# Decoder block on one core: mixer stages reordered and split finer, top-k over 136 candidate sums, chosen keys decoded four units at a time

**Profile.** How to read it: one execution, slowest core, us unless ns; L and a number is a source line. 1 busy time by engine, 2 the same in 40 slices (tenths; PEclk the granted TensorE clock), 3 DMA queues, 4 the chain that set the end, 5 groups by cost and what they waited for, 6 DMA issues and landing times.

```text
span 1730.0 us, 19612 instructions
## 1 busy us (share of the span) xinstructions
PE 1386.5 (80%) x5086; PEld 920.0 (53%) x5086; DVE 1271.2 (73%) x3009; ACT 265.8 (15%) x665; POOL 636.5 (37%) x553
## 2 busy tenths in 40 slices
PE   1678697779966669988948998975989888889883
PEld 0345454557855547555625655643656555556551
DVE  5682343686889987787786787886877877878866
ACT  2022322222123321110100101101101101001101
POOL 0000000000010005557554555574365565566662
PEclk9887888989989999999978999997999999999997
DMA  9950020013443117999999999999999999999995
GB/s 373 359 229 0 0 110 30 32 62 110 134 152 116 67 67 301 381 387 411 389 347 401 377 410 379 375 392 371 408 367 376 405 380 370 409 376 389 409 376 215
DMA packets 140817, 486.23 MB, mean 281 GB/s; under 512 B 15072, under 2 KB 25056, under 8 KB 140384
## 3 DMA queue, kind: packets, MB, share of 16 engines
q0 software_dynamic: 73728, 268.47, 39.5%
q1 hardware_dynamic: 57328, 205.13, 30.6%
q10 hardware_dynamic: 9712, 12.06, 2.0%
HBM read 473.02 MB, written 12.58 MB: 281 GB/s over the span
## 4 chain that ended last, share of the span: by engine, by line
DVE 26%; DMA 24%; PE 18%; issue 18%; POOL 7%; DVEq 3%; ACT 2%; SPq 2%; POOLq 0%; ACTq 0%
DMA work<-in_down,staged 19%; PE mm L1313 6%; POOL work L571 5%; DVE work L1176 5%; PE mm L1408 4%; PE mm L1361 3%; DVE W L1167 3%; DVE W L1166 2%; DMA wring<-in_w_ada 2%; DMA wring<-in_down_tiles 2%; DVE wring L861 2%; DVE x_sb L1190 1%; PE mm L1455 1%; PE att_ps L1424 1%; DVE W L1190 1%
## 5 line engine op out<-in xcount | busy, mean ns | idle before, releaser
L1455 PE MATMUL mm<-h2T,wring 128*128 128x256 f32 x2048 | 467.1, 382 | 46.4 <-DMA wring<-in_down_tiles 46.4
L1455 PEld LDWEIGHTS mm<-h2T,wring 128*128 128x128 f32 x2048 | 392.1, 192 | 155.0 <-issue 83.1
L1176 DVE CUSTOM_DVE_ANT_0 work<-work,x_sb 128x1024 bf16<-128x1024 f32 x256 | 306.9, 1223 | 117.7 <-DMA work<-in_down,staged 116.6
L571 POOL DMA_INDIRECT work<-in_down,staged x256 | 291.0, 1137 | 267.7 <-DVE work L1176 186.2
L571 POOL DMA_INDIRECT work<-in_up,staged x256 | 311.1, 1215 | 172.7 <-DVE x_sb L1190 96.8
L1466 PE MATMUL sc<-h2T,work 128*128 128x512 f32 x256 | 139.3, 671 | 64.0 <-DVE work L1196 63.9
L1190 DVE SCALAR_TENSOR_TENSOR x_sb<-work,x_sb 128x1024 f32<-128x1024 f32 x128 | 164.3, 1284 | 23.0 <-DMA work<-in_up,staged 14.8
L1190 DVE SCALAR_TENSOR_TENSOR W<-work,W 128x1024 f32<-128x1024 f32 x128 | 163.9, 1281 | 14.8 <-DMA work<-in_up,staged 14.8
L1466 PE MATMUL sc<-wring,work 128*128 128x512 f32 x256 | 125.8, 615 | 27.6 <-DVE work L1196 27.6
L548 POOL TENSOR_TENSOR st<-st,halves 128x1 f32<-128x1 f32 (+1 forms) x16 | 11.2, 704 | 357.1 <-DVE st L839 318.0
L1447 PE MATMUL tr<-W 128*128 128x128 f32 x512 | 81.4, 309 | 55.2 <-DVE W L1167 51.9
(11 more groups left out here) (205 smaller groups left out, 1545.2 us busy)
## 6 DMA issues: line engine op xcount, KB each, us to landing
wring<-in_down_tiles SPq DMA_DIRECT2D x128, 512.0 KB, 8.7
wring<-in_up SPq DMA_DIRECT2D x64, 512.0 KB, 6.9
h2T<-in_up SPq DMA_DIRECT2D x64, 512.0 KB, 6.7
wring<-in_w_ada SPq DMA_DIRECT2D x48, 512.0 KB, 6.4
wring<-in_w_query SPq DMA_DIRECT2D x32, 512.0 KB, 3.3
gates_kept<-work ACTq DMA_DIRECT2D x32, 256.0 KB, 2.2
W<-gates_kept SPq DMA_DIRECT2D x2, 4096.0 KB, 12.9
W<-in_w_in SPq DMA_DIRECT2D x3, 2048.0 KB, 17.3
```

Of the source, the lines that this page charges most:

```text
L571: nc.gpsimd.indirect_dma_start(ring[:, r % RING], None, table, bass.IndirectOffsetOnAxis(ap=staged[:, side, r:r + 1], axis=0),).then_inc(a ...
L1176: V.tensor_tensor_reduce(out=dot_junk[:, r % 2], in0=down_ring[:, r], in1=h2[:, b], scale=1.0, scalar=0.0, op0=ALU.mult, op1=ALU.add, accu ...
L1455: last = T.matmul(mm[:, bank, 0:DT], tile_down[slot][:, k], h2T[:, 0, k], start=(k == 0), stop=(k == KD - 1))
```

**Old kernel.**

| | before |
|---|---|
| median of 3 runs | 1744.89 us (1730.89 to 1745.9) |
| profiled execution: time, span | 1732.0 us, 1730.0 us |
| busy: PE, DVE, ACT, POOL | 80%, 73%, 15%, 37% of the span |
| granted TensorE clock, mean | 0.926 |
| moved by DMA | 486.23 MB, mean 281 GB/s |
| Q 7's products end | about 497 us |
| loop over the experts' units begins | about 645 us |

**Reference program.**

```python
def hybrid_mixer(h, ...):
    q, k, v, u_s, v_s = jnp.split(h @ w_in, SPLITS, axis=-1)
    att = sliding_window_attention(rope(q), rope(k), v, sinks)       # window 128, with sinks
    sgu = chunked_spatial_gating(gelu(u_s), gelu(v_s), w_s, b_s, ln_g, ln_b)
    return jnp.concatenate([rms_norm(att), rms_norm(sgu)], -1) @ w_out

def peer_ffn(h, w_query, sub_keys, expert_down, expert_up):           # 8 heads, 128 keys a side
    q = (h @ w_query).reshape(T, 8, 2, 128)
    sc = jnp.einsum('thpd,hpnd->thpn', q, sub_keys)
    sub_s, sub_i = lax.top_k(sc, 16)                                  # 16 best keys of each side
    cand_s = sub_s[:, :, 0, :, None] + sub_s[:, :, 1, None, :]        # 16 x 16 sums
    cand_i = sub_i[:, :, 0, :, None] * 128 + sub_i[:, :, 1, None, :]
    top_s, top_j = lax.top_k(cand_s.reshape(T, 8, 256), 16)
    experts = take_along_axis(cand_i, top_j); gates = softmax(top_s)
    # out = sum over the 128 experts of a token: gate * gelu(down[e] . x) * up[e]
```

**Change tried.** The list of steps is written out. P 1, P 2 and P 3 stand ahead of every W. Stages are split so that each wait has a place of its own: N into N, NM, NX; P into P, PU, PR, PK; LN into LN, LX; O into O, OS, OM, OX; W into WT, W, WM; F1 into F1, FM, FX; ADA_COL into parts of one to four columns. `yn` has a buffer for each block and `xn2` two; `probs` no longer shares memory with the rotation's scratch. On the side of top-k, the sums are 136 in place of 256: the best key of the first side with all 16 of the second, each of the other 15 with the best 8. The rows that decode the chosen positions (is-equal, multiply, sum) are bf16, and for the dense tokens they are made for four units in one go (TC), behind TA (keys) and TB (sums) of each unit. The gathered tokens' units use the same code, one unit at a time. Cut to its core:

```diff
+CAND = 2 * 8 + (TOPK - 1) * 8
...
-TK_IN_W = {NB - 2: (0, 1), NB - 1: (4, 5)}
-    out = [("N", 0), ("ADA_COL", SH1), ("ADA_COL", SC1)]
-    for s in range(NB):
-        out.append(("T", s))
-        if s >= 3:
-            out.append(("F1", s - 3))
-        if s >= 1:
-            out.append(("S1", s - 1))
-        if s >= 3:
-            out.append(("F2", s - 3))
-        if s + 1 < NB:
-            out.append(("N", s + 1))
-        if s >= 1:
-            out.append(("LN", s - 1))
-        out.append(("P", s))
-        if s == 0:
-            out += [("ADA_COL", GT1), ("ADA_ROW", GT1), ("ADA_COL", SH2)]
-        if s == 1:
-            out += [("ADA_COL", SC2), ("ADA_COL", GT2)]
-        if s >= 1:
-            out += [("S2", s - 1), ("G", s - 1)]
-        if s >= 2:
-            out.append(("W", s - 2))
-        if s >= 1:
-            out.append(("O", s - 1))
-        if s >= 2:
-            out.append(("W2", s - 2))
-
-
-    a, z = NB - 2, NB - 1
-    out += [("F1", a - 1), ("S1", z), ("F2", a - 1), ("Q", 0), ("LN", z), ("S2", z), ("G", z), ("W", a), ("O", z),
-            ("W2", a), ("F1", a), ("TK", 2), ("Q", 1), ("TK", 3), ("F2", a), ("W", z), ("W2", z), ("F1", z),
-            ("Q", 2), ("TK", 6), ("F2", z), ("Q", 3)] + [("TK", n) for n in range(7, DENSE_B * PH)]
-
+    out = [
+        ("N", 0), ("NM", 0), ("ADA_COL", SH1), ("NX", 0), ("N", 1), ("ADA_COL", SC1), ("NM", 1), ("T", 0), ("NX",
+        1), ("P", 0), ("PU", 0), ("PR", 0), ("PK", 0), ("S1", 0), ("N", 2), ("T", 1), ("ADA_COL", (GT1, 0, 1)),
+        ("S2", 0), ("NM", 2), ("LN", 0), ("P", 1), ("PR", 1), ("ADA_COL", (GT1, 1, 3)), ("LX", 0), ("ADA_COL",
+        (GT1, 3, 4)), ("NX", 2), ("PK", 1), ("ADA_COL", (GT1, 4, 8)), ("ADA_COL", (SH2, 0, 1)), ("PU", 1), ("O",
+        0), ("G", 0), ("S1", 1), ("ADA_ROW", GT1), ("N", 3), ("ADA_COL", (SH2, 1, 2)), ("OS", 0), ("T", 2),
+        ("NM", 3), ("S2", 1), ("OM", 0), ("LN", 1), ("ADA_COL", (SH2, 2, 3)), ("OX", 0), ("ADA_COL", (SH2, 3,
+        4)), ("NX", 3), ("LX", 1), ("P", 2), ("ADA_COL", (SH2, 4, 5)), ("PU", 2), ("PR", 2), ("ADA_COL", (SH2, 5,
+        7)), ("PK", 2), ("ADA_COL", (SH2, 7, 8)), ("O", 1), ("S1", 2), ("ADA_COL", (SC2, 0, 1)), ("T", 3), ("G",
+        1), ("OS", 1), ("S2", 2), ("ADA_COL", (SC2, 1, 2)), ("LN", 2), ("OM", 1), ("OX", 1), ("ADA_COL", (SC2, 2,
+        3)), ("P", 3), ("ADA_COL", (SC2, 3, 5)), ("PU", 3), ("PR", 3), ("ADA_COL", (SC2, 5, 7)), ("PK", 3),
+        ("LX", 2), ("ADA_COL", (SC2, 7, 8)), ("ADA_COL", (GT2, 0, 2)), ("O", 2), ("WT", 0), ("S1", 3), ("G", 2),
+        ("ADA_COL", (GT2, 2, 3)), ("OS", 2), ("LN", 3), ("OM", 2), ("ADA_COL", (GT2, 3, 5)), ("W", 0), ("LX", 3),
+        ("OX", 2), ("ADA_COL", (GT2, 5, 6)), ("WT", 1), ("WM", 0), ("W2", 0), ("G", 3), ("S2", 3), ("F1", 0),
+        ("W", 1), ("FM", 0), ("ADA_COL", (GT2, 6, 7)), ("O", 3), ("WM", 1), ("FX", 0), ("OS", 3), ("OM", 3),
+        ("WT", 2), ("OX", 3), ("W2", 1), ("ADA_COL", (GT2, 7, 8)), ("F1", 1), ("FM", 1), ("FX", 1), ("F2", 0),
+        ("W", 2), ("F2", 1), ("WM", 2), ("W2", 2), ("WT", 3), ("F1", 2), ("Q", 0), ("FM", 2), ("TA", 0), ("TB",
+        0), ("W", 3), ("TA", 1), ("WM", 3), ("W2", 3), ("FX", 2), ("F2", 2), ("F1", 3), ("FM", 3), ("TB", 1),
+        ("TA", 2), ("TB", 2), ("TA", 3), ("FX", 3), ("TB", 3), ("Q", 1), ("TC", 0), ("TA", 4), ("TB", 4), ("TA",
+        5), ("Q", 2), ("TB", 5), ("TA", 6), ("TB", 6), ("F2", 3), ("TA", 7), ("TB", 7), ("TC", 1), ("TA", 8),
+        ("Q", 3), ("TB", 8), ("TA", 9), ("TB", 9), ("TA", 10), ("TB", 10), ("TA", 11), ("TB", 11), ("TC", 2),
+        ("TA", 12), ("TB", 12), ("TA", 13), ("TB", 13), ("TA", 14), ("TB", 14), ("TA", 15), ("TB", 15), ("TC", 3)
+    ]
...
     out += [("Q", 4 + g) for g in range(4)] + [("TURN", 0), ("ADA_ROW", GT2)]
     return out
+
+
+def ada_part(b):
+
+    return b if isinstance(b, tuple) else (b, 0, KD)
...
@@ -157,7 +145,7 @@
             out += [("q", b), ("k", b)]
-        elif stage == "W":
+        elif stage == "WT":
             out += [("mix", b, half) for half in range(2)]
...
-        cand = from_w(TOPK * TOPK)
+        cand = from_w(CAND)
-        onehot = from_w(2 * TOPK * TOPK).rearrange("p (a j) -> p a j", j=TOPK)
+        onehot = from_w(TOPK * TOPK).bitcast(BF16)
...
+        def key_lists(u, take_, take_u32, hot):
+
+            split = lambda t, a: t.rearrange("p (a u k) -> p a u k", a=a, u=u)
+            return {"index": split(take_u32(2 * u * TOPK), 2), "key": split(take_(u * TOPK).bitcast(BF16), 2),
+                    "best": split(take_u32(u * TOPK), 1)[:, 0], "parts": split(take_u32(2 * u * TOPK), 2),
+                    "pos": split(take_(2 * u * TOPK), 2), "second": split(take_(u * TOPK), 1)[:, 0],
+                    "hot": hot, "units": u}
+
+        of_group = key_lists(4, from_group, lambda n: from_group(n).bitcast(U32),
+                             from_group(4 * TOPK * TOPK).bitcast(BF16))
+
...
-        yn = take(D)
-        rope_tmp = take(2 * ATT_W).rearrange("p (a n) -> p a n", a=2)
-        probs = [take(GROUP * 2 * P), rope_tmp.rearrange("p a n -> p (a n)")]
+        yn = [take(D), h2T[:, 0, 4:8].rearrange("p k n -> p (k n)"), h2T[:, 1, 4:8].rearrange("p k n -> p (k n)"), xn]
+        probs = [take(GROUP * 2 * P) for _ in range(KVH)]
+        rope_tmps = [yn[max(b - 1, 0)].rearrange("p (a n) -> p a n", a=2) for b in range(NB)]
...
-        xn2 = ln_both
+        xn2 = [yn[0], ln_both] * 2
-        diag = pT.rearrange("p j h n -> p (j h n)")[:, 0:4 * P]
-        ones = pT.rearrange("p j h n -> p (j h n)")[:, 4 * P:5 * P]
+        diag = yn[2][:, 0:4 * P]
+        ones = yn[2][:, 4 * P:5 * P]
...
-            ada_order = [b for stage, b in steps() if stage == "ADA_COL"]
+            ada_order = [ada_part(b)[0] * KD + m for stage, b in steps() if stage == "ADA_COL"
+                         for m in range(*ada_part(b)[1:])]
...
             for n in range(2 * KD, 6 * KD):
-                chunk(n, w_ada[ada_order[n // KD] * KD + n % KD])
+                chunk(n, w_ada[ada_order[n]])
...
             for stage, b in steps():
-                if stage == "N":
+                if stage == "NM":
                     rsqrt(x_ms, x_rs, b + 1, st[:, 0:1])
                 elif stage == "LN":
                     rsqrt(var_ready, var_rs, b + 1, stat[:, 3], SGU_H)
-                elif stage == "O":
+                elif stage == "OM":
                     rsqrt(mix_ms, mix_rs, b + 1, st[:, 2:4], 2)
-                elif stage == "W2":
...
+            junk_written = []
+
+            def junk_free(signal, count):
+
+                if junk_written:
+                    act.wait_ge(*junk_written.pop())
+                junk_written.append((signal, count))
+
             for stage, b in steps():
                 if stage == "N":
 
+                    junk_free(x_squared, b + 1)
                     act.wait_ge(x_in[b], 16)
                     if b:
                         bank, turn = TR["x", b - 1, 1]
                         act.wait_ge(tr_full[bank], turn + 1)
                         act.wait_ge(x_ms, b)
                     nc.scalar.activation(junk, x_sb[:, b], ACT.Square, accum_out=st[:, 1:2]).then_inc(x_squared, 1)
+                elif stage == "NX":
                     act.wait_ge(x_rs, b + 1)
                     nc.scalar.activation(xn, x_sb[:, b], ACT.Copy, scale=st[:, 0:1]).then_inc(xn_ready, 1)
                 elif stage == "T":
@@ -667,7 +682,7 @@
                                               tr[:, bank, 0:2 * P].rearrange("p (g n) -> p g n", g=2), ACT.Copy))
                     act.sem_inc(tr_free[bank], 1)
...
+                elif stage == "WT":
+                    if b:
+                        bank, turn = MM["y", b - 1, 1]
+                        act.wait_ge(mm_full[bank], turn + 1)
                     scale_shift(("mix", b, 1), lambda k: actT[:, k],
                                 lambda k: col[:, COL_GOUT + k:COL_GOUT + k + 1], None, actT_act)
+                elif stage == "W":
+                    junk_free(y_squared, b + 1)
                     for half in range(2):
                         bank, turn = MM["y", b, half]
...
+                elif stage == "OS":
+                    junk_free(mix_squared, b + 1)
                     act.wait_ge(sgu_ready, b + 1)
                     link(nc.scalar.activation(junk[:, 512:1024], u_sb[:, b % 2], ACT.Square, accum_out=st[:, 11:12]))
                     act.wait_ge(att_ready, b + 1)
-                    link(nc.scalar.activation(junk[:, 0:512], yn[:, 0:512], ACT.Square, accum_out=st[:, 10:11]))
+                    link(nc.scalar.activation(junk[:, 0:512], yn[b][:, 0:512], ACT.Square, accum_out=st[:, 10:11]))
                     act.sem_inc(mix_squared, 1)
+                elif stage == "OX":
...
-            def ada_col(v):
+            def ada_col(v, first=0, last=KD):
 
                 m = mod[:, v * KD:(v + 1) * KD]
-                for k in range(KD):
+                for k in range(first, last):
```

(188 more changed lines are left out.)

22 lines of the change are left out of this document (9 added, 13 removed).

**Estimate beforehand.** TensorE's products, with waits for VectorE and ScalarE chains between them, set the pace up to the last query product. Terms 50 + 8 - 8 + 2 = 52 us take 1745 to 1693, stated as 1697 us for loop noise, between 1668 and 1727.

**After the run.** New time over old: 0.9712, so faster.

| | before | after |
|---|---|---|
| median | 1737.89 us (1730.64 to 1745.9, 4 runs) | 1687.15 us (1679.58 to 1693.87, 4 runs) |
| ratio to before | | 0.9712, 95% interval 0.9674 to 0.975 |
| profiled execution, span | 1730.0 us | 1683.8 us |
| granted TensorE clock, mean | 0.926 | 0.938 |
| scores of Q 7 copied by ScalarE from | 497.5 us | 442.7 us |

The change is faster by 50.7 us between the medians. The loop of the kernel before begins at 638.5 us, not at the "about 645" that was read from its stretches. An execution over 1.5% above the fastest of its kernel counts as slow and stands in no median and no ratio; of the kernel with only the new top-k these are two of ten, of 1754.82 and 4972.29 us.

What follows compares the result with a forecast made beforehand.

Steps and rivals of the forecast that it cites:

- 58 us were said for the mixer: Up to the last query product: 50 us of TensorE idle time back, plus perhaps 8 us from a higher clock.
- the 8 us that were taken off for top-k: At the end of the query products: top-k has less time and ends behind the last one, costing 8 us.
- Idle time: 50 us said: TensorE, 40 us to the last query product: the next block's products cover most gaps, about 50 us back.
- the 82 us of gaps: TensorE's 86 us idle from 40 to 498 us, without the 4 us in the query projections; the change can act there.
- Clock: 8 us said: TensorE in the mixer: clock 0.82 to 0.87 in gappy stretches, 0.98 without gaps; a denser mixer gets perhaps 8 us.
- 24 us said for 16 units: VectorE's top-k: fewer sums and batched bf16 decode together save some 24 us of VectorE over 16 units.
- not on the path before: VectorE's top-k in the query stretch: 83 us busy in 103, so not on the path, but it must shrink.
- The 120 fewer sums: VectorE's top-k: 120 fewer sums over five passes at 1.35 ns each save about 0.8 us a unit.
- The decode: VectorE's top-k: the batched bf16 decode of chosen positions saves perhaps 0.7 us a unit.
- Loop: 2 us said: Experts' loop: DMA engines are busy 96%, so 1.5 us a unit saved there gives back perhaps 2 us in all.
- The way to be slower: In-order queues: softmax or norm behind another block's work, four blocks lose 5 us each, about 1765 us; slower by over 1%: 0.03.

**Why the prediction was right, and which of its terms were off.**

It said that TensorE's products set the pace up to the last query product, that its idle time there would be filled, and forecast 1697 us. The measured median is 1687.15 us, faster by 50.7 us where 52 us was the sum (from a median of before that then stood at 1745 us and with four runs is 1738). The cause is the one it named, waits that no longer keep TensorE idle; several sizes were off and cancel, so part of the closeness is luck: 58 us were said for the mixer and 55 measured, and the 8 us that were taken off for top-k were not lost.

**The main cause.** TensorE stands idle less in the mixer, and what it does there runs at a higher clock: the last query product ends at 442.7 us in place of 497.5, with 38.5 us less idle time and 16.5 us less busy time for the same matmuls. The turn to the experts then takes as long as before (141 us), and the loop over the units doesn't get shorter (1099.7 us against 1091.5). The gain needs the waits of VectorE's queue at the right places; the order of the products is not enough. With the projections ahead of the output products and with all the new buffers, but coarse stages and the adaLN columns whole, the last query product ended at 507.3 us, later than before the change. There the output product again waited 17.1 us for the scaling directly ahead of it (13.0 us before the change, none after it). Putting the adaLN columns back whole, and nothing else, cost 14.8 us. Two more runs show how much a wait's place weighs, though they are coarser than the kernel before was: joining all split stages cost 35.9 us, and putting only the norm of the output product directly behind the product cost 23.3 us. Each of these is one run. How the 55 us divide between the order, the buffers and the split stages stays open, as the run with coarse stages had two long waits (17.0 and 14.2 us, at the norm of the output product) that the kernel before did not have.

**Idle time: 50 us said, 38.5 measured.** From 40 us to the last query product TensorE was idle 86.3 us before and 47.9 after. The step that 50 of the 82 us of gaps come back was too high. The largest wait left is that of the score products for VectorE to free their banks, 12.3 us (11.9 before): the kernel has one set of banks for the scores, and the change gives them no second.

**Clock: 8 us said, 16.5 measured.** The same matmuls took 371.7 us before and 355.1 after, and the granted clock went from 0.88 to 0.95. Across the kernels, clock and idle time go together: 0.95 with 48 us idle, 0.92 with 59, 0.91 with 60, 0.90 with 70, 0.88 with 86 and with 88, 0.87 with 95. The 23 us loss with the norm of the output product directly behind the product was 12 us idle and 11 us of slower busy time. I had read the link in the stretches of before and priced it at half. (That idle time causes the lower clock was not tested by itself.)

**Top-k as a loss of 8 us behind the last query product: wrong.** The prediction had the top-k end behind the query products. It ended 4 us ahead. VectorE's saving was near in sum: 24 us said for 16 units, 21 us measured as the difference in the end of the last unit. Its two parts were off and cancel. The 120 fewer sums were priced at 1.35 ns each over five passes, 0.8 us a unit; MAX8, FIND_INDEX8 and MATCH_REPLACE8 each got 0.125 us shorter, and forming the sums takes two steps (216 + 277 ns) for one (405 ns), so it is 0.54 us. The decode was priced at 0.7 us a unit and saved about 0.86. But its worth was put too loosely as "not on the path before". With the old top-k in the new order, the last query product ended 5 us later and everything behind the top-k 17 us later, and the kernel took 1701.0 us against 1687.2 (ratios to before 0.9818 and 0.9712). With the new top-k in the old order nothing was gained (ratio 1.0014, interval 0.9983 to 1.0044). The faster products make room for VectorE's saving, and without that saving a third of what they give would be lost at the turn.

**Loop: 2 us said, none found.** There the decode is still one unit at a time, and its short extra steps take most of the saving: VectorE's busy time in the loop fell from 845.3 to 839.8 us, 0.4 us a unit and not 1.5. The new top-k alone shows no gain. The DMA engines are busy 94 to 95% of the loop, which fits this; that they limit it was not tested.

**The way to be slower** was that waits in the in-order queues stand behind another block's work. It didn't come about in the change, and it is real: with coarse stages the same order of products ended the query products 10 us later than the old one, and the kernel took 1747.4 us beside 1740.9 us of the kernel before (one run each). The list's fine places are what keep it away.

**What to carry to other kernels.**

With in-order queues, don't count on a new order of the big products alone; here it gave nothing with coarse stages. Look for the instruction at which VectorE or ScalarE stands while others behind it are ready (the waits of that engine, the longest first), split the stage there, and put ready work of another block between. Price a filled gap on TensorE above its length: here 38.5 us of gaps went, and 16.5 us of busy time at a higher granted clock (0.95 in place of 0.88) went with them. An engine that is off the path is worth a new look after the path has become shorter: here the same saving was worth nothing before and 17 us after. And read a change's effect at the end of its own stage where a later stage varies by as much as the effect, as the loop does here (1093 to 1113 us).

**What the runs showed of the hardware that I had not expected.**

- Of the three decode steps bf16 helped only the multiply, whose operands and result are all bf16. The multiply over 2048 elements took 1226 ns, the is-equal with f32 operands and a bf16 result 2292 ns, and the sum 678 ns for 512 bf16 elements (686 ns in the loop's units) against 686 ns for 512 f32 ones before. The Trainium skill's "VectorE: DVE Perf Modes", section "The perf-mode tier table (the rule you actually need)", has tensor_tensor at 2x for bf16 and 1x for fp32 and tensor_reduce at 1x for both; the trace agrees in all three.
- Going from 256 to 136 elements took MAX8 from 428 to 303 ns and FIND_INDEX8 from 419 to 295 ns: 47% fewer elements, 29% less time. 128 elements take 285 ns.
